# Which engine issues the loads of a transformer layer's two FFNs

## The edit

The `a_in` loads for units 6 to 41 of phase 2, with the waits that guard them, move from SyncE's program to ScalarE's, and so does every second slab of FFN2 from slab 11 on (of 0 to 32). In a pass n of phase 2 ScalarE now issues the load for unit n+6, converts the weights for unit n+5 and then the activations of unit n+6.

```diff
@@ block.sync
             def hidden_in(n):
...
-                if r:
-                    sp.wait_ge(s_a_hi, A_SPLIT0 + A2_AT[n - NU] + 1)
                 sp.dma_start(a_in[r % 2][u][:, 0:len(gs), :], src).then_inc(s_a_in[u], 16)
...
                     down_weights(n + ND - 1)
                 if n == 2:
                     store(GROUPS - 1)
-                if n == LATE_ACT:
-                    wait_stored(sp, GROUPS - 1)
-                if n + NU < UNITS:
-                    hidden_in(n + NU)
...
             raw_slab(NR - 2)
-            for s in range(NR + 2, len(SLABS)):
+            raw_slab(NR + 2)
+            for s in range(NR + 3, len(SLABS), 2):
                 raw_slab(s)
@@ block.scalar
+            def hidden_in(n):
+
+                m, gs, r, u = down_unit(n)
+                src = act_dram[gs[0]:gs[-1] + 1, :, ACT_SLOT[m], :].rearrange("g p t -> p g t")
+                act.wait_ge(s_a_hi, A_SPLIT0 + A2_AT[n - NU] + 1)
+                act.dma_start(a_in[r % 2][u][:, 0:len(gs), :], src).then_inc(s_a_in[u], 16)
...
             load_table(ACT.Sqrt)
+            act.wait_ge(s_mm, len(STEPS))
+            for g in range(GROUPS - 3, GROUPS - 1):
+                wait_stored(act, g)
             for n in range(UNITS):
...
                     for x in range(3, ND - 1):
                         down_high(x)
+                if n == 1:
+                    hidden_high(LATE_ACT)
+                if n and n + NU < UNITS:
+                    wait_unit(act, n - 1)
+                if n == LATE_ACT:
+                    wait_stored(act, GROUPS - 1)
+                if n + NU < UNITS:
+                    hidden_in(n + NU)
                 if n + ND - 1 < UNITS:
                     down_high(n + ND - 1)
-                if n == 1:
-                    hidden_high(LATE_ACT)
                 if n + NU < UNITS:
                     hidden_high(n + NU)
...
                 if s < len(SLABS):
                     split2(s)
+                new = s + NR - 1
+                if new >= NR + 4 and (new - NR) % 2 == 0 and new < len(SLABS):
+                    act.wait_ge(*split_done(new - NR))
+                    act.dma_start(raw2[new % NR][:], t["w2_slabs"][new]).then_inc(s_raw2[new % NR], 16)
```

## The computation

```python
def swiglu(x, wg, wu, wd):
    return (jax.nn.silu(x @ wg) * (x @ wu)) @ wd

h = h + 0.5 * swiglu(rmsnorm(h, g_ffn1), w1_gate, w1_up, w1_down)
n = rmsnorm(h, g_mix)
...                       # two kinds of attention over n, concatenated
h = h + concat(out_a, out_b) @ w_o
h = h + 0.5 * swiglu(rmsnorm(h, g_ffn2), w2_gate, w2_up, w2_down)
return rmsnorm(h, g_final)[:, N_META:]
```

## The kernel as it stood

| | before |
|---|---|
| median of 3 runs | 954.13 us (953.54 to 954.52) |
| the profiled execution: its time, its span | 947.24 us, 945.5 us |
| TensorE matmul busy | 891.9 us, 94% |
| VectorE busy | 601.4 us, 64% |
| ScalarE busy | 446.0 us, 47% |
| TensorE waits in phase 2 for VectorE's drains | 8.1 us once, 2.5 us in two |
| DMA share and rate, 570 to 680 us | 0.61 to 0.62, 174 to 181 GB/s |
| DMA share and rate, 860 to 920 us | 1.00, 331 to 336 GB/s |
| mean granted clock of TensorE, this core | 0.980 |

### One profiled run, no edit

How to read it: one execution, slowest core, us unless ns; L and a number is a source line. 1 busy time by engine, 2 the same in 40 slices (tenths; PEclk the granted TensorE clock), 3 DMA queues, 4 the chain that set the end, 5 groups by cost and what they waited for, 6 DMA issues and landing times.

```text
span 945.5 us, 15958 instructions; the slowest of 8 cores (933.5 to 945.5 us)
## 1 busy us (share of the span) xinstructions
PE 891.9 (94%) x6599; PEld 846.4 (90%) x6599; DVE 601.4 (64%) x766; ACT 446.0 (47%) x659; POOL 253.0 (27%) x184
## 2 busy tenths in 40 slices
PE   1879999999999999999999699999999999998997
PEld 1768999999999999999999699999999987666886
DVE  4998665746566575565677635564474955459884
ACT  5435544444544444544445324333441554477763
POOL 1693555524547354232300000000211520000000
PEclk9879999999999999999999899999999999998999
DMA  9003555584564745313599675656643465559991
GB/s 259 20 1 114 163 160 173 172 248 159 157 214 138 202 139 216 125 46 134 171 239 289 182 169 173 197 167 184 190 135 137 141 214 190 200 197 314 338 345 41
DMA packets 45559, 166.63 MB, mean 176 GB/s; under 512 B 6408, under 2 KB 7984, under 8 KB 33712
## 3 DMA queue, kind: packets, MB, share of 16 engines
q1 hardware_dynamic: 45456, 165.60, 56.5%
q0 software_dynamic: 32, 0.01, 0.0%
HBM read 133.03 MB, written 32.57 MB: 175 GB/s over the span
## 4 chain that ended last, share of the span: by engine, by line
PE 85%; DVE 3%; DMA 3%; POOL 3%; ACT 2%; issue 1%; POOLq 0%; DVEq 0%; ACTq 0%
PE ps L791 26%; PE ps L792 25%; PE ps L793 25%; DMA d_in<-wd_dram 3%; POOL x_sum L2056 2%; PE ps L1101 1%; DVE lo L1968 1%; PE ps L1116 1%; PE ps L907 1%; PE ps L899 1%; DMA d_in<-in_w_down_dram 1%; POOL w_sum L2075 1%; DVE x_lo L1633 1%; ACT d_hi L1279 0%; DVE d_lo L1677 0%
## 5 line engine op out<-in xcount | busy, mean ns | idle before, releaser
L791 PE MATMUL ps<-x_hi,w_hi 128*128 128x260 f32 x1232 | 355.5, 289 | 13.8 <-DVE x_lo L1633 8.0
L792 PE MATMUL ps<-x_lo,w_hi 128*128 128x260 f32 x1232 | 352.5, 286 | 0.0
L793 PE MATMUL ps<-x_hi,w_lo 128*128 128x260 f32 x1232 | 351.2, 285 | 0.0
L791 PEld LDWEIGHTS ps<-x_hi,w_hi 128*128 128x128 f32 x1232 | 235.8, 191 | 17.7 <-issue 6.6
L793 PEld LDWEIGHTS ps<-x_hi,w_lo 128*128 128x128 f32 x1232 | 236.9, 192 | 0.0
L792 PEld LDWEIGHTS ps<-x_lo,w_hi 128*128 128x128 f32 x1232 | 236.1, 192 | 0.0
L791 PE MATMUL ps<-a_hi,d_hi 128*128 128x260 f32 x616 | 175.6, 285 | 10.7 <-DVE h L1700 8.1
L793 PE MATMUL ps<-a_hi,d_lo 128*128 128x260 f32 x616 | 175.3, 285 | 0.0
L792 PE MATMUL ps<-a_lo,d_hi 128*128 128x260 f32 x616 | 175.2, 284 | 0.0
L1647 DVE TENSOR_TENSOR c<-c,ps 128x520 f32<-128x520 f32 x160 | 108.4, 692 | 92.1 <-PE ps L793 91.8
L1638 DVE TENSOR_TENSOR w_lo<-ps,w_hi 128x512 fp32r<-128x512 f32 x140 | 96.1, 686 | 65.8 <-ACT w_hi L1256 65.8
(11 more groups left out here) (237 smaller groups left out, 1250.8 us busy)
## 6 DMA issues: line engine op xcount, KB each, us to landing
raw<-in_w_slabs_dram SPq DMA_DIRECT2D x33, 1024.0 KB, 12.9
a_in<-act_dram SPq DMA_DIRECT2D x34, 520.0 KB, 6.3
act_dram<-c SPq DMA_DIRECT2D x11, 1040.0 KB, 8.8
wd_raw<-in_w_down_dram SPq DMA_DIRECT2D x11, 1024.0 KB, 9.9
wd_dram<-wd_sum SPq DMA_DIRECT2D x11, 1024.0 KB, 10.8
w_raw<-in_w_gate_dram SPq DMA_DIRECT2D x10, 1024.0 KB, 6.3
w_raw<-in_w_up_dram SPq DMA_DIRECT2D x10, 1024.0 KB, 6.2
d_in<-wd_dram SPq DMA_DIRECT2D x20, 512.0 KB, 5.2
```

What stands on the lines that cost most here:

```text
L791: pe.matmul(o, wh, xh, start=first, stop=False)
L792: pe.matmul(o, wh, xl, start=False, stop=False)
L793: return pe.matmul(o, wl, xh, start=False, stop=last)
```

## Expected

TensorE was taken to bound phase 2 of FFN1, with hardly any slack. 954 + 12 (middle rounds) + 3 (start) + 1 (norm) = 970 us, put at 968 us as the loop may be a little faster; range 954 to 980.

## Measured

The kernel now needs 2.1% more time.

The kernel took 974.76 us (median of 4 runs, 969.93 to 980.21), against 953.84 us before (4 runs, 952.02 to 954.52): a ratio of 1.021, 95% interval 1.011 to 1.030. In one of the four runs, of 978.39 us, the cores of one die were slower at a lower clock, and the ratio leaves it out. The profiled execution took 969.93 us, with a span of 967.8 us on its slowest core. Measured again later the change cost less: 958.65 us against 945.64 us, a ratio of 1.013 (1.010 to 1.016).

What follows compares the result with a forecast made beforehand.

Steps and rivals of the forecast that it cites:

- The mechanism: Phase 2 of FFN1: ScalarE's activation loads no longer overlap, so VectorE's splits and drain come later and delay TensorE.
- The middle rounds: Phase 2 round ends: new loop 34.5 us a round against 32, 2.5 us lost at each of five, some 12 us.
- The start: Start of phase 2: unit 6's load goes out later, four and a half loads in series, first drain some 3 us later.
- The norm: Later norm: its squares sit in the same ScalarE queue as the loads, costing another 1 us.
- FFN2: FFN2 slabs: transfers fill the DMA engines either way, ScalarE stays within a slab of VectorE; nothing, give or take 2 us.
- The other way, 951 us: Phase 2: own-queue loads land in under 4.4 us, part of 8.1 us wait goes; faster by over 0.2%: chance 0.13.

## Review

### Why the prediction was right in its direction, and where its sum was not

The main cause of the measured outcome: ScalarE's program waits for one activation load before it issues the next, so that loads which had overlapped stand end to end where they are slow or blocked, and the late ones hold up VectorE's drain, on which TensorE waits. With the change in phase 2 alone the kernel took 955.67 us against 945.62 us; with the same loads on the same queue but two under way (and the first issued some 8 us earlier), 947.50 us; with the change in FFN2 alone, 944.95 us.

**The mechanism** (loads in series, a split ahead of the drain, TensorE paying) was forecast and is what the runs show. It does not act where the forecast put most of its cost.

**The middle rounds: wrong.** The prediction had 4.8 us for the load and 1.08 us for the conversion in each pass, some 6.0 us against TensorE's 5.81 us, and so 2.5 us lost at each of five round ends, 12 us. The loss in the middle was nil: between 560 and 680 us TensorE was busy for 118.8 us after, for 117.5 us before. The step that failed is the conversion as part of the loop. ScalarE's program runs ahead of the arithmetic queued on the engine. Where the loads stand end to end, the next is issued 0.06 us after a conversion of 1.08 us begins (523.70 and 523.76 us), and in the middle one went out before the conversion ahead of it had begun (594.00 and 594.21 us). The program stops at the waits for a landing and for the end of a unit. A landing took 5.3 us in the median and fits into a unit: issues came 5.81 us apart.

**The start: too small.** 3 us were forecast. The wait for the first drain grew from 8.1 to 12.8 us, and to 13.3 us in a second profile, with the change in phase 2 alone; in the mean of the eight cores the first drain came 36.1 us into the phase before and 42.4 us with phase 2 alone. There a load takes more than 4.8 us: from issue to conversion 12.6, 6.1 and 6.2 us in turn (511.10 to 523.70, 523.76 to 529.90, 529.96 to 536.11), the first of them while 1.8 MB of activations are stored and the DMA engines are busy for 0.97 of the time. The prediction priced a load by a stretch with a DMA share of 0.59, and that does not hold at the start.

**The norm: too small.** 1 us was forecast. TensorE's wait there grew from 0.9 to 3.4 us, and to 4.9 us with phase 2 alone, as the squares' waits for GpSimd now delay a load by some 10 us.

**The clock: left out.** After a longer wait the clock is at its lower level for longer, and TensorE starts a matmul every 0.22 us in place of 0.12: after the first drain's wait for 4.0 us before and for 5.6 us with phase 2 alone, after the norm's wait not at all before and for 3.6 us with phase 2 alone. In the 40 us from 520 us on it was 0.83 on average, against 0.91, and in the norm's 60 us 0.94, against 1.00; the two levels are 1.2 and 2.4 GHz. The sum with phase 2 alone: from the phase's first weight load to the loads near its end 494.79 to 723.64 us, 228.9 us, against 495.42 to 713.91 us, 218.5 us. Of these 10.4 us the three waits make 19.8 - 11.5 = 8.3 us; the other 2.1 us fit the lower clock (an estimate: at half speed the 5.2 us more at the lower level lose some 2.6 us). The rest of the span takes 228.4 us in both (723.64 to 952.00 us, and 713.91 to 942.32 us).

**FFN2: right, with a surprise beside it.** Nothing was forecast, and with the change in FFN2 alone nothing was measured; beside the late cores of the whole change up to some 2 us stay open (958.65 us against 956.78 us for the change in phase 2 alone, on one chip). But in the first profile of the whole change the part from 724.59 to 964.73 us took 240.1 us, 11.7 us more than before, with the 0.80 clock; phase 2 took 227.6 us, 9.1 us more. So of that profile's loss about a half goes with a clock that the same program did not have when it was measured again. That the measured 974.76 us, 20.9 us above before, lies within the range of 954 to 980 us was helped by this. The forecast of 14 us is near the change's own cost (13.0 us for the whole, 10.1 and 11.1 us for phase 2 alone), and that is luck: it holds 12 us for the middle rounds that were not there, while the start, the norm and the clock, taken at 4 us together, cost those 10 us or more.

**The other way, 951 us** (loads on a queue of their own land sooner and the loop keeps up), was half right: the loop did keep up in the middle rounds, but not because loads landed in under 4.4 us, as it supposed. They took 5.3 us there, against 5.4 us before, and a conversion that is not part of the loop leaves room for that. It was not worth anything, since the start of the phase is decided by loads that had been issued early and overlapping.

The Trainium skill, "DMA: Bandwidth & Descriptors", section "Issuing engines are not separate DMA queues", states that DMAs started by the scalar, sync or gpsimd engine run on the same 16 DMA engines and interleave, and that starting them from several engines saves only the sequencer's time for issuing. The runs agree: with every second slab of FFN2 on ScalarE's queue the kernel took 944.95 us against 945.62 us.

### What to carry to other kernels

Before a load is moved to a computing engine's program, read what that program waits for between two loads. If it is the landing of the load itself, loads that overlapped are put in series; issuing one load further ahead took back 8 of the 10 us here. Price the new loop with durations from the stretch where the DMA engines are full, and look at what else stands ahead of the issue, as the norm's squares do here.

### What the runs showed of the hardware

ScalarE issues DMAs ahead of its own queued arithmetic: with two activation loads under way, an issue at 497.60 us stands ahead of a conversion of weights (497.96 us) and of an activation function of 1.93 us (498.91 us) that both stand before it in the program. The issues keep their order among themselves, and so does the arithmetic, but not one against the other. So a DMA that needs an earlier ACTIVATE's result needs a semaphore for it, and a conversion's time is no reason to expect a later issue.

TensorE has a third granted clock. In the first profile of the whole change all eight cores were granted 0.81 on average between 900 and 945 us, with TensorE busy all the time; there the starts of its matmuls are an even 0.26 us apart, against 0.23 us when the same program was measured again and granted 1.00. So a clock lower by 19% cost about 13% of the pace. The Trainium skill, "TensorE: Matmul & The Clock Gate", section "Seeing it yourself", states that a peak-current limit takes a whole die to 13/16 of full speed, 1.95 GHz, once three of its cores run dense matmuls. The 0.81 agrees with that level. The rule does not agree: in the six other profiles here FFN2 ran on all eight cores at 1.00 between 880 and 930 us. Nor does the lower clock always take a whole die, as far as mean clocks tell: in the execution of 980.21 us each die had two cores at 0.980 or more and two at 0.960 or less. What decides when the limit comes, no run here shows. In the one profile that has it the part after phase 2 took 11.7 us longer than before on the slowest cores.
